# A ninth ring slot for the gathered expert rows, paid for with two of six query-weight slots

## The chip, the cores and the metric

The kernel runs on 1 core of one Trainium2 chip. The metric is the device time of one execution in microseconds (us); for the kernel before it is the median of three runs. A profiled execution is one more run, recorded by the hardware profiler; its span is what the trace covers.

## The reference, cut to what matters

One decoder layer on 512 tokens of width 1024: a gated convolution and a sparse attention side by side, an output projection, and then a PEER channel mixer, which is where the change lies:

```python
def peer(xn, wq, subkeys, u, v):
    q = (xt @ wq).reshape(t, PEER_HEADS, 2, PEER_DKEY // 2)
    sc = jnp.einsum('thcd,hcnd->thcn', q, subkeys)
    ...  # top 16 of each key half, top 16 of their sums: eidx and gate, 128 experts a token
    def chunk(args):
        xc, ec, gc = args
        h = jnp.einsum('td,tkd->tk', xc, u[ec])
        a = gc * jax.nn.gelu(h)
        return jnp.einsum('tk,tkd->td', a, v[ec])
```

Each token picks 128 of 16384 experts, and each expert is a row of `u` and a row of `v`, 1024 float32 each. So 512 x 128 pairs of rows have to be fetched from device memory by index, 8 KB a pair.

## The kernel before, in words

The host lays `u` and `v` side by side (`uv`), so that one row of 2048 float32 holds a pair. The tokens are worked in TILES = 4 tiles of 128, and a tile's experts are fetched in NQ = 128 gathers. **One gather** is one indirect DMA issued by GpSimd (L697): 128 row pairs, one to a partition, 1 MB. There are 512 of them. Each lands in a slot of a ring in SBUF, `ring`, of RING = 8 slots.

What happens to gather n, all in program order on each engine:

- ScalarE makes a selection matrix `sel` (L885), and TensorE multiplies it with the tile's activations to spread them over 128 partitions in PSUM (`spread_x`, L1212; banks `turn` and `att_ps` in turn, two gathers ahead).
- VectorE waits for the landing and for the spread row, and forms the 128 dot products with the `u` half in one instruction (L1601).
- After every fourth gather (GRP = 4, a group) VectorE and ScalarE do the GELU and the gate on 4 columns (L1610 to L1619, L900), and TensorE then multiplies the `v` halves of the four slots into `acc` (`values_out`, L1195, 16 matmul records). The last four of them raise `v_used`, one for each slot.
- GpSimd may issue gather n only when `v_used` has reached n - RING + 1 (L696). So slots come free in fours, when a group's values are done.

The order of all the other work is a table written out by hand (`first_plan`, `later_plan`, `schedule`): between the gathers of tile t, in 128 gaps, stand the steps of attention, output projection, norms, query projection and top-k for tile t + 1. The steps for tile 0 stand ahead of the first gather. The table does not depend on the ring or on the query slots.

**Query weights.** The projection to queries (step `pq`, L1164) goes head by head, two pieces of 128x1024 float32 (512 KB) a head, 16 pieces a tile. They don't fit in SBUF together: the pieces are loaded by SyncE (L646) into the slots of `stream`, WQ_SLOTS = 6, and `wq_plan` (L96) works out which piece goes where. Odd tiles take the heads in the opposite order, so that the pieces still in the slots are used first. The slot used longest ago is the one refilled, and its load waits for `stream_used`. The first four slots of `stream` also carry the weights of the first part of the program (SLOTS = 4); slots 4 and 5 serve there as the two halves of a scratch pair, `w_parts[0]`, in which a weight is kept split in two.

SyncE's queue is in order: for each tile a store of an earlier tile's output (L628), the load of the tile's residual rows (L635), then the tile's query weight loads.

Of the kernel before, what the change touches and what calls it, by code (L numbers as in the profile page):

```python
# [46 lines left out]
EPS = 1e-6  # L47
NEG = -1e30
GELU_C = float(np.sqrt(2.0 / np.pi))
RING = 8  # L50
GRP = 4
PASSES = PH // 2
PER = KTOT // PASSES
# [3 lines left out]
ZG = 3  # L57
SELS = 3
SLOTS = 4
WQ_SLOTS = 6  # L60
KEYS = 2


# [32 lines left out]
def wq_plan():  # L96


    holds = {slot: None for slot in range(WQ_SLOTS)}
    filled = {slot: sum(n % SLOTS == slot for n in range(N1)) if slot < SLOTS else 0 for slot in range(WQ_SLOTS)}  # L100
    oldest = list(range(SLOTS, WQ_SLOTS)) + [n % SLOTS for n in range(N1 - SLOTS, N1)]
    replaces = {n % SLOTS: ("phase1", n) for n in range(N1 - SLOTS, N1)}
# [256 lines left out]
def layer(nc, A, out):  # L359
    WIDE, TURN, wq = wide_order(), turn_order(), wq_plan()  # L360
    with ExitStack() as ctx:
        where = {}

        def sb(name, shape, dt=F32):
            where[name] = -(-nc.sbuf_base // 32) * 32
            return ctx.enter_context(nc.sbuf_tensor(name, shape, dt))

        def over(name, shape, host, at=0):

            return nc.alloc_sbuf_tensor_at(name, shape, F32R, offset=where[host] + 4 * at)  # L370

        def sem(name):
            return ctx.enter_context(nc.semaphore(name))
# [13 lines left out]

        flat = sb("ring", [P, RING * 2 * D + 32 * ZG * GRP + 32])
        ring = flat[:, 0:RING * 2 * D].rearrange("p (s d) -> p s d", d=2 * D)
        zbuf = flat[:, RING * 2 * D:RING * 2 * D + 32 * ZG * GRP + 32]  # L390
        w_out = sb("w_out_sb", [P, DC, D])
        xh = sb("xh", [P, 2, D])
        xn2 = sb("xn2", [P, D])
        xcat = sb("xcat", [P, 2, D], F32R)
        keys_s = sb("keys_s", [P, KEYS, 2, P])
        stream = sb("stream", [P, WQ_SLOTS, D])
        subk = sb("subk", [P, HC, P])
# [78 lines left out]
        xn = [over("xn_hi", [P, DC, SEQ], "ring", 8192), over("xn_lo", [P, DC, SEQ], "w_out_sb", CC * D)]  # L476

        w_parts = [[over(f"w_{part}{k}", [P, D], host, (at + i) * D) for i, part in enumerate(("hi", "lo"))]
                   for k, (host, at) in enumerate((("stream", SLOTS), ("xh", 0), ("xcat", 0)))]
        wg = flat[:, 7808:8000]  # L480
        wg_parts = [over("wg_hi", [P, DC, GATES], "ring", 8000), over("wg_lo", [P, DC, GATES], "ring", 4128)]
        ln1 = convT[:, 0:2, :].rearrange("p a s -> p (a s)")
# [21 lines left out]
        w_out_in = [sem(f"w_out_in{i}") for i in range(2)]  # L504
        streamed = [sem(f"streamed{i}") for i in range(WQ_SLOTS)]
        stream_used = sem("stream_used")
# [40 lines left out]
        x2_lo = sem("x2_lo")  # L547
        landed = [sem(f"landed{i}") for i in range(RING)]
        sel_parts = sem("sel_parts")
# [103 lines left out]
        def _(pool):  # L653
# [35 lines left out]
            for t in range(TILES):  # L689
                for q in range(NQ):  # L690
                    n = t * NQ + q
                    r = q // GPP
                    if q % GPP == 0:
                        pool.wait_ge(idx_ready, t * PASSES + r + 1)
                    if n >= RING:
                        pool.wait_ge(v_used, n - RING + 1)  # L696
                    nc.gpsimd.indirect_dma_start(  # L697
# [1023 lines left out]
```

## Time and profile before

| | |
|---|---|
| time, median of 3 runs | 1750.55 us (1748.62 to 1754.4) |
| the profiled execution's own time | 1760.19 us |
| its span in the trace | 1758.5 us |
| mean granted TensorE clock | 0.811 |
| busy: PE / DVE / ACT / POOL | 72% / 67% / 21% / 28% of the span |
| moved by DMA | 592.43 MB, of it 536.90 MB by the gathers' queue |
| first gather issued, last values done | 231.1 us, 1749.5 us |

PE is TensorE, DVE VectorE, ACT ScalarE, POOL GpSimd, SP SyncE. The profiled execution is 9.6 us above the median of the plain runs. Until 231 us the first tile is prepared; from there to the end the gathers run, and in their shadow the next tile's work. After the last step of tile 3 (about 1500 us) only gathers are left.

### The profile page before, as it was taken

Reading aid. Unit: us, or ns where it says so; the run is one execution under the profiler, and the core shown is the slowest. Engines: PE = TensorE matmul, PEld = TensorE weight load, DVE = VectorE, ACT = ScalarE, POOL = GpSimd, SP = SyncE. Lnnn points to the kernel's source line nnn. Section 1 sums busy time; section 2 is a strip of 40 time slices with the busy share of each in tenths; the row PEclk is TensorE's granted clock in tenths of the full one; section 3 lists DMA queues with packets and bytes.
Section 4 is the critical chain, followed back from the end, with each engine's and each line's share of the span. In section 5 each row is a group of like instructions: output and inputs, shape, how many; then the busy total and the mean of one; then the engine's idle time right before and its main releaser. Section 6 shows DMA issues by size and latency. Waiting matters only on the chain.

```text
span 1758.5 us, 18875 instructions
## 1 busy us (share of the span) xinstructions
PE 1258.2 (72%) x6076; PEld 667.4 (38%) x6076; DVE 1178.3 (67%) x3216; ACT 374.3 (21%) x1109; POOL 495.6 (28%) x539
## 2 busy tenths in 40 slices
PE   6999856677876647688867567888766566666664
PEld 5778643233333324244424233344333333112121
DVE  4235689866667777776778678676677787555555
ACT  4224111123111121133111211243111211111110
POOL 0000022333333323242323233333323233333331
PEclk9999977787987878698888687798977777676666
DMA  7350587999899989999799889998899889999996
GB/s 245 99 178 25 205 333 299 351 391 381 315 382 393 393 318 375 374 407 367 303 403 388 362 315 377 362 404 348 326 408 403 322 339 367 389 396 391 395 387 260
DMA packets 89009, 592.43 MB, mean 337 GB/s; under 512 B 10449, under 2 KB 11089, under 8 KB 22993
## 3 DMA queue, kind: packets, MB, share of 16 engines
q0 software_dynamic: 73728, 536.90, 76.8%
q1 hardware_dynamic: 15184, 54.33, 8.6%
q8 instruction: 50, 0.82, 0.2%
q14 instruction: 47, 0.38, 0.1%
HBM read 588.05 MB, written 2.10 MB: 336 GB/s over the span
## 4 chain that ended last, share of the span: by engine, by line
PE 37%; DMA 28%; DVE 21%; issue 7%; POOL 6%; ACT 1%; SPq 0%; POOLq 0%; DVEq 0%; ACTq 0%
DMA ring<-uv_dram,idxq 28%; PE acc L1195 11%; DVE ring L1601 8%; POOL ring L697 6%; PE att_ps L1212 4%; PE acc L949 4%; PE wide L1164 4%; PE wide L1144 3%; PE turn L1212 3%; PE wide L949 3%; PE wide L1049 2%; DVE bi L1435 1%; DVE best L1431 1%; PE wide L998 1%; DVE cand L1433 1%
## 5 line engine op out<-in xcount | busy, mean ns | idle before, releaser
L697 POOL DMA_INDIRECT ring<-uv_dram,idxq x512 | 487.1, 951 | 1064.1 <-PE acc L1195 896.8
L1601 DVE CUSTOM_DVE_ANT_0 ring<-ring,turn 128x1024 f32<-128x1024 f32 x256 | 312.2, 1219 | 157.0 <-DMA ring<-uv_dram,idxq 132.0
L1601 DVE CUSTOM_DVE_ANT_0 ring<-ring,att_ps 128x1024 f32<-128x1024 f32 x256 | 311.8, 1218 | 144.3 <-DMA ring<-uv_dram,idxq 139.9
L1212 PE MATMUL att_ps<-xcat,sel 128*128 128x512 f32 x512 | 228.5, 534 | 236.4 <-DVE ph L1601 235.0
L1212 PE MATMUL turn<-xcat,sel 128*128 128x512 f32 x512 | 220.2, 516 | 213.8 <-DVE ph L1601 176.3
L1195 PE MATMUL acc<-ring 128*32 128x512 f32 x2048 | 348.7, 815 | 7.3 <-DVE ring L1619 7.2
L885 ACT ACTIVATE sel<-block_cols,one_row 128x128 fp32r<-128x128 f32 x512 | 198.2, 395 | 355.8 <-PE turn L1212 250.8
L1212 PEld LDWEIGHTS turn<-xcat,sel 128*128 128x128 f32 x512 | 90.6, 222 | 413.7 <-DVE ph L1601 282.6
L1212 PEld LDWEIGHTS att_ps<-xcat,sel 128*128 128x128 f32 x512 | 97.6, 232 | 310.9 <-DVE ph L1601 304.2
L1164 PEld LDWEIGHTS wide<-probs,stream 128*128 128x128 f32 x1024 | 144.1, 219 | 7.5 <-issue 1.1
L1195 PEld LDWEIGHTS acc<-ring 128*32 128x32 f32 x2048 | 66.4, 137 | 206.5 <-issue 157.3
L1164 PE MATMUL wide<-probs,stream 128*128 128x128 f32 x1024 | 143.3, 301 | 0.9 <-ACT probs L844 0.9
L900 ACT ACTIVATE pt<-pt 128x4 f32<-128x4 f32 x128 | 26.3, 205 | 372.9 <-DVE pt L1611 372.4
L1295 DVE TENSOR_TENSOR w_lo<-stream,w_hi 128x1024 fp32r<-128x1024 f32 x22 | 26.8, 1221 | 44.8 <-ACT w_hi L727 44.6
L1049 PE MATMUL wide<-kT,qT 64*128 64x128 f32 (+3 forms) x128 | 54.6, 537 | 0.0
L1619 DVE SCALAR_TENSOR_TENSOR ring<-pt,pg 128x16 f32<-128x16 f32 x128 | 24.1, 189 | 33.8 <-DVE pg L1612 33.3
L1063 PEld LDWEIGHTS wide<-vtok,probsT 128*128 128x128 f32 x288 | 41.7, 200 | 4.6
L1601 DVE DVE_READ_ACCUMULATOR2_ANT ph<- 128x1 f32 x512 | 42.3, 83 | 0.0
L1415 DVE TENSOR_TENSOR wide<-wide,causal 128x128 f32<-128x128 f32 x64 | 18.9, 296 | 33.5 <-PE wide L1049 33.5
L874 ACT ACTIVATE bexp<-bdiff 128x16 f32<-128x16 f32 x32 | 6.9, 216 | 161.7 <-DVE bdiff L1454 161.7
L853 ACT ACTIVATE atmp<-wide 128x64 f32<-128x64 f32 x48 | 10.8, 224 | 136.9 <-PE wide L1063 136.9
L1063 PE MATMUL wide<-vtok,probsT 128*128 128x64 f32 x288 | 39.2, 274 | 0.0
(233 smaller groups left out, 1385.9 us busy)
## 6 DMA issues: line engine op xcount, KB each, us to landing
stream<-wq_dram SPq DMA_DIRECT2D x46, 512.0 KB, 8.7
stream<-wpack_dram SPq DMA_DIRECT2D x30, 512.0 KB, 4.3
ring<-uv_dram,idxq POOLq DMA_INDIRECT x512, 9.8
w_out_sb<-w_out_dram SPq DMA_DIRECT2D x2, 2048.0 KB, 8.1
ring<-x_dram SPq DMA_DIRECT2D x4, 512.0 KB, 6.5
xh<-x_dram SPq DMA_DIRECT2D x4, 512.0 KB, 7.1
out_dram<-xn SPq DMA_DIRECT2D x4, 512.0 KB, 8.4
subk<-subk_dram SPq DMA_DIRECT2D x1, 1024.0 KB, 9.0
```

The source lines that it names most:

```text
L697: nc.gpsimd.indirect_dma_start(out=ring[:, n % RING, :], out_offset=None, in_=A["uv"], in_offset=bass.IndirectOffsetOnAxis(ap=idxq[:, r, q ...
L885: nc.scalar.activation(sel[:, n % SELS, :], block_cols[:, :, :].rearrange("p b k -> p (b k)"), ACT.Copy, scale=one_row[:, j % 2, i:i + 1]) ...
L900: nc.scalar.activation(z, z, ACT.Tanh, scale=GELU_C).then_inc(tanh_ready, 1)
L949: ins = nc.tensor.matmul(banks[:, use % 2, :], w[a][:, c, :], xn[b][:, c, :], start=(c == 0 and (a, b) == parts[0]), stop=(c == DC - 1 and ...
L1049: nc.tensor.matmul(wide[:, use % 2, 0:(t + 1) * P], qT[rows, j, t * P:(t + 1) * P], kT[rows, b, 0:(t + 1) * P], start=True, stop=True).the ...
L1063: ins = nc.tensor.matmul(to, probsT[:, n % 2, kb * P:(kb + 1) * P], vtok[:, kb, b, (h // HPG) * HD:(h // HPG + 1) * HD], start=(kb == 0), ...
L1144: ins = nc.tensor.matmul(wide[:, use % 2, :], lhs, w_out[:, c + CC * (name == "ya"), i * 512:(i + 1) * 512], start=(c == 0), stop=(c == CC ...
L1164: ins = nc.tensor.matmul(wide[:, use % 2, a * P:(a + 1) * P], w[:, c, :], xT2[:, c * P:(c + 1) * P], start=(c == 0 and p == 0), stop=(c == ...
L1195: ins = nc.tensor.matmul(acc[32 * j:32 * j + 32, half, :], zbuf[:, at:at + 32], ring[:, n % RING, D + half * 512:D + (half + 1) * 512], st ...
L1212: ins = nc.tensor.matmul(xb[n % 2][:, half, :], sel[:, n % SELS, :], xcat[:, j // 2, half * 512:(half + 1) * 512], start=True, stop=True)
L1295: v.tensor_tensor(w_parts[m % NSP][1][:], stream[:, n % SLOTS, :], w_parts[m % NSP][0][:], ALU.subtract).then_inc(w_lo, 1)
L1601: v.tensor_tensor_reduce(ring[:, s, 0:D], ring[:, s, 0:D], xb[n % 2][:, :, :].rearrange("p a d -> p (a d)"), 1.0, 0.0, ALU.mult, ALU.add, ...
```

## The change

RING goes from 8 to 9 and WQ_SLOTS from 6 to 4, which takes the same room in SBUF (a ring slot holds 2048 float32 on a partition, a query slot 1024). The scratch pair that lay in `stream` slots 4 and 5 moves into the new ring slot, at element 16 x 1024 of the ring; it is used only ahead of the first gather.

```diff
-RING = 8
+RING = 9
...
-WQ_SLOTS = 6
+WQ_SLOTS = 4
...
-                   for k, (host, at) in enumerate((("stream", SLOTS), ("xh", 0), ("xcat", 0)))]
+                   for k, (host, at) in enumerate((("ring", 16), ("xh", 0), ("xcat", 0)))]
```

In the order of the instructions this shows at three places. The first is the GpSimd queue where the gathers begin (`v_used` is raised by the value matmuls, `idx_ready` when a quarter of a tile's indices is there):

```order
 L697 DMA ring<-uv_dram,idxq 128x2048 [waits idx_ready]
-L697 DMA ring<-uv_dram,idxq 128x2048 x7
-L697 DMA ring<-uv_dram,idxq 128x2048 [waits v_used] x24
+L697 DMA ring<-uv_dram,idxq 128x2048 x8
+L697 DMA ring<-uv_dram,idxq 128x2048 [waits v_used] x23
 L697 DMA ring<-uv_dram,idxq 128x2048 [waits v_used,idx_ready]
 L697 DMA ring<-uv_dram,idxq 128x2048 [waits v_used] x31
```

Nine gathers go out without a wait for a slot instead of eight. From then on each gather waits for a value of `v_used` that is one lower than before.

The second is SyncE's queue from the last loads of the first part on (`w_lo` is raised when a weight of the first part has been read, `stream_used` when a query piece has):

```order
 L635 DMA xh<-x_dram 128x1024 [waits conv_full1]
 L637 DMA w_out_sb<-w_out_dram 128x4096
-L646 DMA stream<-wq_dram 128x1024 x2
 L646 DMA stream<-wq_dram 128x1024 [waits w_lo] x4
-L646 DMA stream<-wq_dram 128x1024 [waits stream_used] x10
+L646 DMA stream<-wq_dram 128x1024 [waits stream_used] x12
 L635 DMA xh<-x_dram 128x1024
-L646 DMA stream<-wq_dram 128x1024 [waits stream_used] x10
+L646 DMA stream<-wq_dram 128x1024 [waits stream_used] x12
```

Four pieces instead of six are loaded ahead of tile 0's projection, and tiles 1, 2 and 3 load 12 pieces each instead of 10: 52 loads in all instead of 46. The third is TensorE's queue at the first two heads of tile 0's projection (`streamed` is raised when a piece has landed, a number for each slot):

```order
-L1164 MATMUL wide<-probs,stream 128x128 [waits turn_free1,streamed4,turn_free0,wide_free0]
-L1164 MATMUL wide<-probs,stream 128x128 x7
-L1164 MATMUL wide<-probs,stream 128x128 [waits streamed5]
+L1164 MATMUL wide<-probs,stream 128x128 [waits turn_free1,streamed2,turn_free0,wide_free0]
+L1164 MATMUL wide<-probs,stream 128x128 x7
+L1164 MATMUL wide<-probs,stream 128x128 [waits streamed3]
 L1164 MATMUL wide<-probs,stream 128x128 x7
```

Only the slots waited for differ; the rows of TensorE, VectorE and ScalarE are otherwise the same in number and order.

## Rows read from the trace of the kernel before

**Rows 1.** The page: the span, and its DMA share in 40 slices, in tenths.
```profile
span 1758.5 us, 18875 instructions
DMA  7350587999899989999799889998899889999996
```

**Rows 2.** Waits, whole span: engine, line, released by; us in total, times, longest.
```profile
POOL ring L697 <- PE acc L1195: 896.8, 126, 15.0
...
DVE ring L1601 <- DMA ring<-uv_dram,idxq: 271.9, 237, 2.8
```

**Rows 3.** Windows: busy us (instructions) of PE, PEld, DVE, ACT, POOL; then PEclk, DMA share, GB/s.
```profile
240.00:1500.00 1260.00, 890.80 (x4450) 454.56 (x4454) 924.52 (x2620) 265.13 (x850) 397.54 (x418) 0.80 0.92 364
1520.00:1720.00 200.00, 131.91 (x454) 41.43 (x454) 103.10 (x226) 32.20 (x95) 69.67 (x75) 0.70 0.99 394
760.00:800.00 40.00, 33.73 (x171) 17.66 (x172) 28.49 (x65) 13.70 (x46) 11.47 (x13) 0.91 1.00 415
1000.00:1040.00 40.00, 21.92 (x106) 10.74 (x106) 31.72 (x90) 6.01 (x18) 10.65 (x11) 0.74 0.74 285
```

**Rows 4.** Timeline of DVE at the end: start, us, what, idle time before and its releaser.
```profile
1530.71 1.22 DVE L1601 CUSTOM_DVE_ANT_0 ring<-ring,att_ps 128x1024 f32<-128x1024 f32 x1 [1.25 <-DMA ring<-uv_dram,idxq]
...
1533.19 1.22 DVE L1601 CUSTOM_DVE_ANT_0 ring<-ring,turn 128x1024 f32<-128x1024 f32 x1 [0.34 <-DMA ring<-uv_dram,idxq]
...
1540.61 1.22 DVE L1601 CUSTOM_DVE_ANT_0 ring<-ring,att_ps 128x1024 f32<-128x1024 f32 x1 [1.24 <-DMA ring<-uv_dram,idxq]
...
1544.05 1.22 DVE L1601 CUSTOM_DVE_ANT_0 ring<-ring,turn 128x1024 f32<-128x1024 f32 x1 [1.30 <-DMA ring<-uv_dram,idxq]
...
1743.70 1.22 DVE L1601 CUSTOM_DVE_ANT_0 ring<-ring,att_ps 128x1024 f32<-128x1024 f32 x1 [1.21 <-DMA ring<-uv_dram,idxq]
```

**Rows 5.** Timeline of POOL at the same place.
```profile
1529.60 0.94 POOL L697 DMA_INDIRECT ring<-uv_dram,idxq  x1 [0.31 <-issue]
1536.74 0.94 POOL L697 DMA_INDIRECT ring<-uv_dram,idxq  x1 [6.20 <-PE acc L1195]
```

**Rows 6.** The chain that ended last, two stretches: start, us, what.
```profile
339.36 2.99 PE acc L1195 x16
...
359.97 2.92 PE acc L1195 x16
...
381.70 3.69 PE acc L1195 x16
...
1522.05 3.69 PE acc L1195 x16
...
1529.60 10.99 DMA ring<-uv_dram,idxq
...
1543.12 3.56 PE acc L1195 x16
```

**Rows 7.** The page, DMA issues: count, KB each, median us to landing.
```profile
stream<-wq_dram SPq DMA_DIRECT2D x46, 512.0 KB, 8.7
```

**Rows 8.** Tile 0's projection: PE timeline; SP's first refill; landing of the 10 refills.
```profile
211.81 3.74 PE L1164 MATMUL wide<-probs,stream 128*128 128x128 f32 x32
...
203.62 0.33 SPq L646 DMA_DIRECT2D stream<-wq_dram  x1
...
DMA to landing us min/median/max: 3.4/3.9/4.4
```

**Rows 9.** Tile 1's projection, heads 0 and 1 on PE; landing of its 10 loads.
```profile
492.64 1.95 PE L1164 MATMUL wide<-probs,stream 128*128 128x128 f32 x16
...
518.41 1.95 PE L1164 MATMUL wide<-probs,stream 128*128 128x128 f32 x16
...
DMA to landing us min/median/max: 6.6/8.6/10.1
```

## The prediction

> **What bounds the kernel now.** I read the page's slices first. From the seventh slice on the DMA engines are busy for eight or nine tenths of nearly every slice, up to the end of the span [rows 1]. No compute engine comes close to that. The waits come second: GpSimd, which issues the gathers, waited 126 times and 896.8 us for TensorE's value matmuls, so it always has the next gather ready and lacks a slot; VectorE waited 237 times, 271.9 us, for a gather to land [rows 2]. A slot is short while data is short, and that can only be so if the DMA engines run dry now and then between the release of four slots and the next landings.
>
> The third view, the windows, says how often [rows 3]. From 240 to 1500 us, with the next tile's work in the gaps, the DMA share is 0.92 and the rate 364 GB/s; one stretch reaches 415 GB/s at share 1.00, another falls to 285 at 0.74. From 1520 to 1720 us, with nothing but gathers, the share is 0.99 and the rate still only 394 GB/s.
>
> The fourth view, the timeline of the dot products, gives the size of the loss [rows 4]. In the last part each product starts as soon as its gather has landed. When gathers queue behind one another the products stand 2.48 us apart (three from 1533.19 to 1540.61 us: 2.47; 1530.71 to 1533.19: 2.48). That is the engines' pace, 1 MB in 2.48 us. But from 1540.61 to 1544.05 us it is 3.44: at 1536.74 us GpSimd issued the first gather after a wait of 6.20 us, with only the two or so still in flight that were issued up to 1529.60 us [rows 5], and these did not last until the new one had got going. The 80 products from 1533.19 to 1743.70 us make 79 steps of 2.665 us instead of 2.48: **14.6 us lost**.
>
> The chain of waits shows the circuit behind it [rows 6]: value matmuls free slots, four issues, a leg of DMA (10.99 us in the row), product, GELU, the next but one group's value matmuls. From 1522.05 to 1543.12 us one circuit took 21.07 us, and it carries 8 gathers, the ring's length. At the engines' pace these are 8 x 2.48 = 19.84 us. With tile work beside it, the circuits from 339.36 and from 359.97 us took 20.61 and 21.73. So 0.8, 1.9 and 1.2 us were lost. The chain has 45 such DMA legs after 240 us, 34 before 1500 and 11 after.
>
> **The ninth slot.** GpSimd still issues four gathers after each group's values, but always one ahead of where it was: when a group is released there is one more gather in flight, worth up to 2.48 us of cover. No engine gets an instruction more for it. The bounds: nothing, if the consumer would have been late anyhow, and 2.48 us for each leg, 45 x 2.48 = 112 us, if every leg was starved by that much.
>
> - *Last part.* 14.6 us are lost. Losses such as the 3.44 us step come at the first gather of a group and are smaller than the new cover; some single steps later in a group are longer too, and a deeper queue doesn't help those. I take two thirds: **-10 us** (bounds 0 and -14.6).
> - *240 to 1500 us.* 34 legs. The three circuits lost 1.3 us on average, and stretches like 1000 to 1040 us, at share 0.74, lost more than the cover; I take 1.7 a leg, 58 us. Not all is kept: once a leg is shorter, the steps of TensorE and VectorE in the gaps, which the chain runs through between the legs, decide next. VectorE waited for data at only 147 of some 420 products here. I keep three fifths, which is my choice and not a row: **-35 us** (bounds 0 and 34 x 2.48 = -84).
>
> What is late next, where the DMA wait goes: in the last part, the spread of the group's third product, which stands on TensorE behind the value matmuls (3.69 us in the chain), and the engines' own pace. That pace is the floor and stays.
>
> **The query weights.** Six more loads, 52 for 46 [rows 7]. A load is half of a gather's bytes, so it takes 1.24 us of the engines' time: 6 x 1.24 = **+7.4 us** where the engines are the limit, 0 where they are idle. I take it whole.
>
> *Does TensorE wait for a piece?* Tile 0: the first four pieces are loaded early as before. Piece 4, head 2's first, now waits for the use of piece 0. That use released SyncE at 203.62 us, and a refill lands in 3.4 to 4.4 us, so by 208; head 2 starts at 211.81 us [rows 8]. The second piece is needed some 2 us after the first and its slot comes free about 3.4 us later than the first slot: it lands by 211.4, over 2 us early. Later heads are 4.8 us apart, for two loads of 1.24 us in a nearly empty queue. Cost 0; were the cover gone, up to 4 us once. Later tiles: the load for head 2 is issued after head 0's first use, at 492.64 us, head 1 comes at 518.41, head 2 a like step later; it lands after 6.6 to 10.1 us, with some 50 us to go [rows 9]. Cost 0. SyncE is in order, so the next store and residual load stand behind the tile's last query load, which now waits for use 11 instead of use 9, a head or so later; both are needed many gaps after that. Cost 0. The moved scratch pair is read by the same instructions; 0.
>
> **Sum.** -10 - 35 + 7.4 = -37.6 us. The profiled execution took 1760.2 us, so 1722.6 by it; it was 9.6 us above the median of the runs, so **1713 us** against 1750.55.
>
> **A rule against the change.** The stretch at 415 GB/s [rows 3] shows a rate well above the mean of 364. The Trainium skill (DMA: Bandwidth & Descriptors, section Specifications) gives about 358 GB/s as a core's share of the device memory. By that rule a gather would take 2.93 us, there would be no idle time to win, and the time would not fall; the rows at 394 and 415 GB/s disagree with it.
>
> **The rivals.**
>
> 1. *The rate is the memory's, not the queue's* (the rule above). Then a deeper queue gains nothing, and six more loads of 0.52 MB at 364 GB/s cost 8.6 us: 1759 us. Against it: steps of 2.48 us whenever gathers queue. For it: the share of 0.99 in the last part, where I claim 10 us. Chance 0.03.
> 2. *The consumers decide* (the slower one). In the gaps from 240 to 1500 us the chain runs through TensorE's and VectorE's steps, and each gather that lands earlier only waits longer in its slot. The ninth slot then saves nothing there, and the loads cost 7.4 us: 1758 us less what the last part gives. It decides from where less than 2 us are won in all. For it: GpSimd's longest wait, 15.0 us, and 270 or so products that did not wait for data. Against it: 45 DMA legs on the chain. Chance 0.04.
> 3. *A small gain*: the last part's 10 us and as much again elsewhere at most, less 7.4: 1738 to 1753 us, 1747 in the middle. The chain may have second paths nearly as long, so that a leg's gain is used up at once. Chance 0.15.
> 4. *Nearly all starvation goes*: legs of 2.48 us each, with 14.6 at the end, -84 - 14.6 + 7.4 = -91: 1659 us. For it: each DMA dry spell that falls at a late product also moves later gathers. Chance 0.08 for anything below 1685.
> 5. *The change does not do what it says.* The order of the instructions shows the ninth free gather and the 12 loads, so no chance.
>
> **How the numbers follow.** The forecast, 1685 to 1738 us, has 0.70. What a measurement here can tell from no change is about 0.3%, 5.3 us. Faster by more: the forecast, rival 4 and somewhat under half of rival 3, 0.84. Within: most of the rest of rival 3 and a trace of rivals 1 and 2, 0.10. Slower by more: 0.06. The range of 8 in 10 runs from 1686 to 1747 us: it leaves out rival 4, and rivals 1 and 2 with the slow half of 3.
>
> **What would show it.** In the profile of the changed kernel: 52 query loads instead of 46 and 3.1 MB more; GpSimd's wait for the value matmuls shorter in total; VectorE's wait for the landings well below 271.9 us in the long part; the last 79 steps at about 2.54 us instead of 2.665, with no step of 3.4 us at a group's start as a rule; a rate of 405 GB/s or more from 1520 us on; the DMA share from 240 us on above 0.94. TensorE must show no wait for a query piece. I am wrong in the first step if the last part keeps its 2.665 us, in the second if it speeds up but the part with tile work does not, and in the third if a query piece is late.

## The result, and the profile after

The changed kernel takes **1680.91 us** (median, 1674.73 to 1683.23) against 1752.47 us for the kernel before beside it; the ratio is 0.9588, 95% interval 0.9554 to 0.9621. That is 72 us faster. The forecast was 1713 us with a range down to 1686, so the direction was right and the size was not: the time lies below the range.

The page of the changed kernel, its span, the DMA share by slices and the query loads:

```profile
span 1681.5 us, 18881 instructions
...
DMA  6341379899999989999899989999899899999996
...
stream<-wq_dram SPq DMA_DIRECT2D x52, 512.0 KB, 8.3
```

The span is 77 us shorter than that of the execution shown of before [rows 1] and has six query loads more [rows 7]. The waits, over the whole span:

```profile
POOL ring L697 <- PE acc L1195: 813.1, 125, 15.0
...
DVE ring L1601 <- DMA ring<-uv_dram,idxq: 162.9, 162, 3.4
```

GpSimd waited 83.7 us less for a slot, and VectorE 109 us less for data [rows 2], in 162 waits instead of 237. The windows, in the columns of [rows 3]: first the stretch with the next tile's work in the gaps, then gathers alone.

```profile
240.00:1425.00 1185.00, 860.95 (x4398) 445.10 (x4398) 912.86 (x2596) 262.06 (x842) 391.51 (x412) 0.82 0.96 387
1440.00:1640.00 200.00, 133.63 (x470) 43.09 (x474) 110.33 (x240) 33.44 (x99) 74.02 (x79) 0.71 1.01 421
```

Two things are to be seen. The rate in the first stretch rises from 364 to 387 GB/s. And in the second it rises from 394 to 421 GB/s, although the DMA share was 0.99 already: **a share near 1 does not mean that the engines run at their pace**. The timeline of the products in the last part is now flat, at a group's start too:

```profile
1454.17 1.22 DVE L1601 CUSTOM_DVE_ANT_0 ring<-ring,turn 128x1024 f32<-128x1024 f32 x1 [1.25 <-DMA ring<-uv_dram,idxq]
1456.65 1.22 DVE L1601 CUSTOM_DVE_ANT_0 ring<-ring,att_ps 128x1024 f32<-128x1024 f32 x1 [1.25 <-DMA ring<-uv_dram,idxq]
1459.13 1.22 DVE L1601 CUSTOM_DVE_ANT_0 ring<-ring,turn 128x1024 f32<-128x1024 f32 x1 [0.34 <-DMA ring<-uv_dram,idxq]
1461.62 1.22 DVE L1601 CUSTOM_DVE_ANT_0 ring<-ring,att_ps 128x1024 f32<-128x1024 f32 x1 [1.26 <-DMA ring<-uv_dram,idxq]
...
1666.73 1.22 DVE L1601 CUSTOM_DVE_ANT_0 ring<-ring,att_ps 128x1024 f32<-128x1024 f32 x1 [1.21 <-DMA ring<-uv_dram,idxq]
```

At 1459.13 us a group begins, and its step is 2.48 us, where [rows 4] had 3.44. The chain of waits there, start, us and what:

```profile
1459.16 3.69 PE acc L1195 x16
...
1465.46 11.03 DMA ring<-uv_dram,idxq
...
1479.02 3.69 PE acc L1195 x16
```

From value matmuls to value matmuls it is 19.86 us, against 21.07 in [rows 6]: eight gathers at 2.48 us are 19.84, so nothing is left to win in it. With nine slots the circuit still carries eight gathers: they are two groups of four, and not the ring's length as the prediction had it. The chain's DMA legs after 240 us fell from 45 to 34: 23 in the long part, where there were 34, and 11 in the last.

To place the time I number the 512 products in the trace. Below, "long part" is the time from the first product to the 425th, and "last part" the 87 steps after it. This is one profiled execution each; three of kernels with the same ring of 8 in the long part gave 1272.2, 1272.3 and 1282.7 us, so some 10 us between two executions mean nothing.

| kernel | ring, query slots | long part, us | a step of the last part, us |
|---|---|---|---|
| ring of 7 | 7, 4 | 1421.3 | 2.980 |
| before | 8, 6 | 1272.2 | 2.662 |
| four query slots alone | 8, 4 | 1272.3 | 2.665 |
| ninth slot in the last part only | 9, 4 | 1282.7 | 2.501 |
| ninth slot in the long part only | 9, 4 | 1209.1 | 2.626 |
| the change | 9, 4 | 1210.6 | 2.500 |
| ring of 10, two query slots | 10, 2 | 1193.1 | 2.519 |
| ring of 10, four slots early | 10, 2 | 1191.6 | 2.519 |
| half the bytes | 9, 4 | 1142.4 | 1.765 |

The change gave 61.6 us in the long part, 14.1 us (87 x 0.162) in the last, and the rest of the 77 us ahead of the first product (239.99 to 238.62 us). Kernels with at least four query slots have their first product between 237.6 and 240.8 us, so this rest is scatter.

What VectorE and TensorE did in the long part is worth a look, because the account below rests on it. The windows run from the first product to the 425th; each is followed by VectorE's wait for data in it. Before, then after:

```profile
239.99:1512.14 1272.15, 897.45 (x4470) 456.68 (x4474) 930.04 (x2632) 266.44 (x854) 401.29 (x422) 0.80 0.92 365
...
DVE ring L1601 <- DMA ring<-uv_dram,idxq: 166.8, 151, 2.8
...
238.62:1449.21 1210.59, 875.73 (x4470) 450.63 (x4473) 927.29 (x2632) 265.86 (x854) 401.77 (x423) 0.82 0.96 387
...
DVE ring L1601 <- DMA ring<-uv_dram,idxq: 72.4, 75, 3.4
```

VectorE waited 94 us less for data, yet the long part became only 62 us shorter; its work is the same (930 and 927 us), so about a third of the 94 us turned into waits for other engines. TensorE, at a granted clock of 0.82 instead of 0.80, was busy 22 us less with the same matmuls.

### The profile page after: what moved, and what is told of

Read it like the earlier page. It is cut to its first block, busy times and chain, and to the rows that moved or that the text cites. A ratio compares the mean times of both kernels' runs of the same rounds, so it can differ in the third digit from the quotient of the medians.

```text
span 1681.5 us, 18881 instructions
## 1 busy us (share of the span) xinstructions
PE 1230.7 (73%) x6076; PEld 658.8 (39%) x6076; DVE 1175.4 (70%) x3216; ACT 373.2 (22%) x1109; POOL 495.1 (29%) x539
## 4 chain that ended last, share of the span: by engine, by line
PE 42%; DMA 23%; DVE 23%; issue 7%; POOL 3%; ACT 1%; SPq 0%; POOLq 0%; DVEq 0%; ACTq 0%
DMA ring<-uv_dram,idxq 23%; PE acc L1195 11%; DVE ring L1601 9%; PE att_ps L1212 4%; PE wide L1164 4%; PE acc L949 4%; PE wide L1144 4%; PE turn L1212 4%; POOL ring L697 3%; PE wide L949 3%; PE wide L1049 2%; DVE bi L1435 2%; DVE best L1431 1%; PE wide L930 1%; PE wide L998 1%
## 5 line engine op out<-in xcount | busy, mean ns | idle before, releaser
L1212 PE MATMUL att_ps<-xcat,sel 128*128 128x512 f32 x512 | 219.9, 516 | 206.6 <-DVE ph L1601 206.1
L1212 PE MATMUL turn<-xcat,sel 128*128 128x512 f32 x512 | 214.1, 503 | 191.5 <-DVE ph L1601 155.3
L1195 PE MATMUL acc<-ring 128*32 128x512 f32 x2048 | 344.3, 806 | 7.6 <-DVE ring L1619 7.5
L949 PE MATMUL acc<-xn_hi,w_hi 128*128 128x512 f32 x96 | 39.0, 406 | 0.0
```

What stands on the lines that cost most here:

```text
L949: ins = nc.tensor.matmul(banks[:, use % 2, :], w[a][:, c, :], xn[b][:, c, :], start=(c == 0 and (a, b) == parts[0]), stop=(c == DC - 1 and ...
L1195: ins = nc.tensor.matmul(acc[32 * j:32 * j + 32, half, :], zbuf[:, at:at + 32], ring[:, n % RING, D + half * 512:D + (half + 1) * 512], st ...
L1212: ins = nc.tensor.matmul(xb[n % 2][:, half, :], sel[:, n % SELS, :], xcat[:, j // 2, half * 512:(half + 1) * 512], start=True, stop=True)
```

## The experiments

Two theories stood against each other once the result was known. **A**: a starved leg's loss comes back whole, because the other engines' own work is well below the data's pace. **B**: second paths are nearly as long (the prediction's three fifths), and the surplus came from something else, such as loads that cost nothing or a last part that gave more. The ratios are to the kernel before, run on the same chip.

**1. The six loads alone.** Against the changed kernel:

```diff
-RING = 9
+RING = 8
...
+        spare = sb("spare", [P, 2, D])
...
-                   for k, (host, at) in enumerate((("ring", 16), ("xh", 0), ("xcat", 0)))]
+                   for k, (host, at) in enumerate((("spare", 0), ("xh", 0), ("xcat", 0)))]
```

> Ring of 8 as before, but four query slots (52 query loads instead of 46); the scratch pair gets room of its own. It prices the six loads alone, against the kernel before. If they cost what the prediction's sum says, +7.4 us (ratio 1.004). If they fall into idle DMA time, 0 to +2 us (1.000 to 1.001), and the ring slot's own gain is then 72 us, not 79.

1.0006 (0.9973 to 1.0039): 1 us, between -5 and +7. The full price of +7.4 us (1.0042) lies just outside. Its windows show where the bytes went:

```profile
240.00:1500.00 1260.00, 891.17 (x4442) 452.28 (x4442) 923.82 (x2619) 264.49 (x850) 396.94 (x417) 0.81 0.93 367
```

367 GB/s at share 0.93 where before had 364 at 0.92 [rows 3]: into time in which the engines had been idle. So the ninth slot's own gain is about 73 us, if the loads cost as little beside nine slots, where the engines idle less (share 0.96); no run takes the loads away there.

**2 and 3. The ninth slot in one part only.** The ring has nine slots in both, but in one part a gather waits as if it had eight:

```diff
-                    if n >= RING:
-                        pool.wait_ge(v_used, n - RING + 1)
+                    held = 8 if n < 424 else RING
+                    if n >= held:
+                        pool.wait_ge(v_used, n - held + 1)
```

(the third run has `n >= 424`.)

> The changed kernel, but a gather before number 424 waits as if the ring had 8 slots; only the last 88 gathers use the ninth. Prediction's size for this part: -10 us from the slot, so with the loads about -3 us against before (ratio 0.998). If every step of the last part falls to 2.48 us: -14.6 us from the slot, -7 to -14 us in all (0.992 to 0.996).

0.9923 (0.9891 to 0.9955): -13.5 us, with the loads in it. The interval runs from -19 to -8 us and leaves out the prediction's -3. The last part's steps fell to 2.501 us, so nearly all of its loss came back (87 x 0.161 = 14.0 us) and not two thirds.

> The reverse: the ninth slot is used up to gather 423, and the last 88 gathers wait as if there were 8. Prediction's size: -35 us from the slot plus 7.4 for loads, ratio 0.984. If the prediction was wrong here and not in the last part: -55 to -65 us, ratio 0.963 to 0.969, and the two parts add up to the change's -72 us.

0.9608 (0.9562 to 0.9653): -69 us, somewhat more than the -55 to -65 us expected for a long part that was mis-sized; only the interval reaches into that range. Its last part still steps at 2.626 us. The two parts, each with the loads in it, add up to 82 us where the change has 72; both intervals together allow the difference. In the profiled executions the split is 62 and 14.

**4. One slot less.** Ring of 7 with four query slots; slot 8's room is left empty.

```diff
-RING = 9
+RING = 7
```

> Ring of 7, four query slots. One slot taken away instead of added. If a slot is worth up to a gather's pace (2.48 us) on each of some 45 circuits of the chain: at least the 112 us of that bound, since circuits that were not starved before become so; +110 to +200 us (ratio 1.06 to 1.11). If the starved time is a fixed overhead that hardly depends on the ring's length, +70 us at most (1.04).

1.0988 (1.0926 to 1.1051), +174 us, within what theory A expects. The step of the last part is 2.980 us. A slot is worth 149 us in the long part from 7 to 8 and 62 from 8 to 9. From 7 to 8 nearly all of it is VectorE's wait for data in that part, which is 320.0 us with seven slots and 166.8 with eight.

**5. Half the bytes.** From gather 9 on only the `u` half is fetched; the `v` halves stay those of the first nine gathers. All other work is done.

```diff
-                        out=ring[:, n % RING, :], out_offset=None, in_=A["uv"],
+                        out=ring[:, n % RING, 0:D if n >= RING else 2 * D], out_offset=None, in_=A["uv"],
```

> The changed kernel, but from gather 9 on only the u half of each row pair is fetched (0.5 MB a gather); the v halves stay those of the first nine gathers, everything else is worked as before. It shows how far behind the data the other engines' own work is. If the second paths were nearly as long, as the prediction's three fifths supposes, the time stays at 1640 us or more. If they are well below the data's pace, so that a starved leg's loss comes back whole, 1580 us or less.

0.8808 (0.8763 to 0.8853), 1548.44 us: theory A's side. The products' group of lines in its profile:

```profile
L1601 DVE CUSTOM_DVE_ANT_0 ring<-ring,turn 128x1024 f32<-128x1024 f32 x256 | 312.0, 1219 | 67.6 <-PE turn L1212 61.6 <-DMA ring<-uv_dram,idxq 4.6 <-issue 0.3
L1601 DVE CUSTOM_DVE_ANT_0 ring<-ring,att_ps 128x1024 f32<-128x1024 f32 x256 | 311.0, 1215 | 12.4 <-DMA ring<-uv_dram,idxq 5.8 <-PE att_ps L1212 5.5
```

VectorE waits 10.4 us for data in all. What its products wait for now is the spread row (61.6 us from the `turn` bank), which the prediction had named as next in the last part. The long part takes 1142.4 us, 130 us below the kernel before and 68 us below the changed one:

```profile
238.64:1381.00 1142.36, 849.24 (x4466) 435.26 (x4466) 921.68 (x2632) 265.06 (x855) 401.86 (x423) 0.84 0.64 219
```

So the other engines' own paths are not nearly as long as theory B needs. Two things keep this from being theory A in full. VectorE's wait for data in the long part, 166.8 us before, is all but gone, and the time fell by 130 us, so again a part turned into other waits. And this kernel ran at a granted clock of 0.84 in the long part, with TensorE busy 48 us less than before: at the clock of the full kernel the other engines' pace would lie higher than 1142 us, by how much is not shown.

**6. Slots free sooner, one by one.** The value matmuls go slot by slot instead of half by half.

```diff
-                for half in range(2):
-                    for j in range(GRP):
+                for j in range(GRP):
+                    for half in range(2):
```

> The changed kernel with the value matmuls in the order slot by slot (both halves of one slot, then the next) instead of half by half: the first of the four slots comes free about 2.7 us earlier, the last at the same time. If cover is all that matters: another -10 to -25 us against the changed kernel (ratio to before 0.945 to 0.953). If the four column groups of TensorE gain by alternating, the matmuls get longer and the release is no earlier: 0.96 or above.

0.9579 (0.9534 to 0.9623), 1684.46 us: no gain on the changed kernel. The matmuls did not get longer, 795 ns against 806. But the edit left the release of the slots where it was, as the chain near the end of the span shows:

```profile
1601.04 3.74 PE acc L1195 x16
1604.79 0.08 issue
1604.87 0.94 POOL ring L697
...
1620.92 3.75 PE acc L1195 x16
...
1624.75 0.94 POOL ring L697
...
1625.99 0.94 POOL ring L697
...
1627.23 11.01 DMA ring<-uv_dram,idxq
```

GpSimd's first issue comes 3.83 us after the start of the value matmuls. In the changed kernel it is 3.82 us (1459.16 to 1462.98):

```profile
1459.16 3.69 PE acc L1195 x16
1462.85 0.13 issue
1462.98 0.94 POOL ring L697
```

In the trace the value matmuls of the four slots run four at a time in either order, and in each of the 128 groups the four raises of `v_used` come at the end, within 0.18 us of one another (0.13 in the changed kernel). So no slot came free sooner, and this run does not test whether cover by earlier slots would help. The second expectation had the release no earlier, which came true, but through longer matmuls, which did not. That the time did not change (long part 1209.8 us) is what an unchanged release would give. In the last part there was nothing to win in any case: the circuit is at 8 x 2.48 us already (19.88 us from row to row).

**7 and 8. Two query slots, ring of 9 and of 10.** The early weights' slots 2 and 3 move to a spare tensor, or in the ring of 10 into the tenth slot:

```diff
-RING = 9
+RING = 10
...
-WQ_SLOTS = 4
+WQ_SLOTS = 2
...
+        early = [stream[:, 0, :], stream[:, 1, :], flat[:, 18 * D:19 * D], flat[:, 19 * D:20 * D]]
...
-                sp.dma_start(stream[:, n % SLOTS, :], src).then_inc(streamed[n % SLOTS], 16)
+                sp.dma_start(early[n % SLOTS], src).then_inc(streamed[n % SLOTS], 16)
```

> Ring of 9 with two query slots: 58 query loads, and tile 0's projection loads each head only after the one before. It is the partner of the next run. If loads in the gather phase are nearly free, as the ring-8 run had it: 0.960 to 0.964, some 2 to 5 us over the changed kernel, for TensorE's waits at tile 0. If they cost 1.24 us each: +7 us and those waits, 0.966 to 0.970.

0.9644 (0.9599 to 0.969), 1694.55 us, some 10 us over the changed kernel by the ratio of the result (0.9588). It lies between the two expectations, and the interval reaches into both, so it does not decide on the price of a load. The waits of its first 240 us explain more than half of the 10 us: TensorE stood still for query pieces, which the changed kernel never does.

```profile
PE wide L1166 <- DMA stream<-wq_dram: 6.8, 5, 2.7
```

The first product comes at 244.8 us instead of 238.6. The long part, with six more loads, is 3.3 us longer, within the scatter.

> Ring of 10 in the room of the two query slots. The last part is at the engines' pace already (2.48 us), so only the long part can gain. One slot brought it 149 us from 7 to 8 and 62 us from 8 to 9. If the gain halves again with each slot, -30 us against the ring of 9 with the same two query slots, 0.942 to 0.948 of before; if what is left is the tile boundaries' own work, -10 us at most, 0.955.

0.9507 (0.9469 to 0.9545), 1671.88 us: 23 us under its partner. The tenth slot brought the long part 21 us (1213.9 to 1193.1), not the 30 of a series that halves, and the last part nothing. Yet it is more than the 10 us of the other expectation, so the ratio meets neither.

**9 and 10. Ring of 10 without the early waits.** The ten pieces used ahead of the first gather go round four slots, two of them in the tenth ring slot, which is still free then:

```diff
+            if (t, p) == (0, 2 * FIRST_PS):
+                holds = {slot: holds[slot] for slot in range(WQ_SLOTS)}
+                oldest = [slot for slot in oldest if slot < WQ_SLOTS]
             what = 2 * head_at(t, p // 2) + half_at(t, p % 2)
```

> Ring of 10 and two query slots, but the ten pieces that tile 0's projection needs ahead of the first gather go round four slots, two of them in the ring's tenth slot, which no gather has used yet. In the two runs before, TensorE waited for pieces there and the first product came at 244 us instead of 239. If that was the only loss beside the ring, the first product is back at 239 us and the time some 5 us below the ring of 10 with two slots: 0.946 to 0.949 of before, 15 to 20 us under the changed kernel. If the loss of the two-slot kernels lies in the gather phase, no better than 0.951.

> The changed kernel once more, on the same chip as the run beside it, so that the two can be compared: 0.956 to 0.962 of before.

**1665.52 us** (1664.82 to 1668.21), ratio 0.9454 (0.9418 to 0.9491); the changed kernel beside it 1682.21 us, 0.9547 (0.9505 to 0.9588), a little faster than expected. The first product is back at 239.2 us, as expected. This version beats both: 17 us under the changed kernel, in the middle of the 15 to 20 expected. Its windows have 396 GB/s at share 0.97 in the long part:

```profile
240.00:1425.00 1185.00, 870.69 (x4462) 446.70 (x4462) 922.03 (x2623) 264.63 (x851) 399.29 (x421) 0.82 0.97 396
```

## Why the prediction was right and where it was wrong

- **What bounds the kernel: right.** Slots and data were short at once; one slot more made both waits shorter. The direction, the circuit through the ring and the engines' pace of 2.48 us as a floor are borne out by the flat steps after, and by the ring of 7.
- **The last part, -10 us: mis-sized.** It was -14 us. I held back a third for longer steps later in a group, because "a deeper queue doesn't help those". It does: the mean step is 2.500 us, so 1.8 us are left of 15.8 over the 87 steps.
- **The long part, -35 us: the step that failed.** This term of the sum measured -61.6 us. It was a product of two choices: a loss of 1.7 us a leg over 34 legs, 58 us, where the three circuits read had lost 1.3 on average (one of them lies in the last part), and a kept share of three fifths, "which is my choice and not a row". Half the bytes shows that the reason given for the discount, second paths nearly as long as the starved one, does not hold in that strength. Which of the two factors was off stays open. Counted by legs, 58 us kept whole comes near the measured 62; but the legs did not shrink one by one, 11 of 34 left the chain, and the agreement may be luck. Counted by VectorE's waits, the wait for data fell by 94 us and two thirds of it were kept, so the loss was sized too small and the share of three fifths was nearly right. Part of what was kept can also be TensorE's higher clock, 0.82 for 0.80, which the prediction did not have: at most the 22 us by which its busy time fell, and no run separates it.
- **The 147 waits for data.** The prediction held it against the gain that only 147 of some 420 products waited for data. What counts is their sum: they come to 159.8 us in the same window, which left room for all of the 62.

```profile
DVE ring L1601 <- DMA ring<-uv_dram,idxq: 159.8, 147, 2.8
```

- **The loads, +7.4 us: too much.** Measured about +1 us, -5 to +7, beside a ring of 8. I had written that they cost nothing where the engines are idle, and then took them whole, though the same rows had a share of 0.92.
- **No wait for a query piece: right.** Tile 0's refills landed in 3.5 to 4.4 us, head 2 ran with no wait, and the first product kept its time. That this was near the edge the two-slot kernel shows (6.8 us of waits).
- **The rivals.** The memory rate as a limit is out: 421 GB/s held for 200 us. The Trainium skill (DMA: Bandwidth & Descriptors, section Specifications) gives about 358 GB/s, which is the 716 GB/s of a memory stack divided by its two cores; as a limit for this kernel, which runs on one core, the measurement contradicts it and decides. Consumers as the limit (rival 2) is out in both parts, and so is the small gain (rival 3). Rival 4, nearly all starvation gone, came nearest: it had -91 us and a chance of 0.08 for anything below 1685 us, which is where the time lies. But its mechanism, 2.48 us from each of 34 legs, did not happen either: VectorE still waited 72 us for data in the long part.

The three errors had one sign: two gains were discounted and one cost was taken whole, each without a row. Without them the sum is -58 - 14.6 + 0 to 7.4, or -65 to -73 us. This is hindsight, and the 58 in it is itself an estimate above what the circuits showed.

## What to carry to other kernels

Where a ring's producer waits for slots and its consumer for data in the same stretch, write down the pace of the queued transfer, here 2.48 us, and hold the mean step against it. The difference is the most that a deeper ring can give; other engines' waits can be part of it, as in the long part here, and a busy share near 1 does not rule a loss out. Before discounting a gain for second paths, find how far the other engines' own work lies below, for example with half the bytes, and read the granted clock beside it, as it was higher there. Before reading a run that should free slots sooner, look in its trace whether they came free sooner. An extra slot is worth less each time, here 149, 62 and 21 us in the long part, and room for it can be had from buffers that are only needed before the ring starts.

## What the runs showed of the hardware

- The gather's queue moved 394 GB/s at a DMA share of 0.99 with a ring of 8, and 421 GB/s at 1.01 with a ring of 9, over 200 us each with nothing but gathers. The share counts the time that packets are under way; from these pairs, it was about 5% longer for the same bytes in the starved kernel.
- TensorE's granted clock did not suffer from the higher pace: 0.70 before and 0.71 after in these windows, 0.80 and 0.82 in the long part. In the ring of 7, which idles more, the long part had 0.76, and with half the bytes 0.84. The matmuls are the same in all four, and TensorE was busy with them for 968, 897, 876 and 849 us of the long part with seven, eight and nine slots and with half the bytes.
- The value matmuls of four slots, each slot's into its own 32 partitions of `acc`, ended together whether they were issued half by half or slot by slot: the four releases came within 0.13 and 0.18 us.
